# Neighbourhood attention: both heads of a pair in one step of TensorE, masked bias made per mask kind

**Trace summary.** The page is one execution under the profiler, slowest core; times in us unless marked ns, Lnnn a source line. Parts: engine busy times, 40 slices in busy tenths (PEclk is TensorE's granted clock), DMA queues, the critical chain, the costliest instruction groups (busy, mean ns, idle before and its releaser), DMA issues.

```text
span 2549.5 us, 34800 instructions
## 1 busy us (share of the span) xinstructions
PE 2396.9 (94%) x13485; PEld 1954.8 (77%) x13485; DVE 1016.7 (40%) x1530; ACT 881.0 (35%) x1507; POOL 994.7 (39%) x520
## 2 busy tenths in 40 slices
PE   6999989999999998999999999999977996999997
PEld 2777877888888886898887888887966586877766
DVE  3144152222222246532552422224995714245452
ACT  2433233222232324324553422233222633344442
POOL 1676336444354522223653444443451334211112
PEclk8999999999999999998999999999987987999998
DMA  7454214323333321113212333322221021211111
GB/s 254 132 149 124 83 50 139 100 77 100 98 116 91 115 68 58 59 53 64 22 14 76 100 91 96 93 91 67 83 67 42 1 67 50 67 42 42 42 34 42
DMA packets 75452, 201.26 MB, mean 79 GB/s; under 512 B 25520, under 2 KB 26800, under 8 KB 75312
## 3 DMA queue, kind: packets, MB, share of 16 engines
q1 hardware_dynamic: 71616, 194.54, 26.1%
q10 hardware_dynamic: 3696, 4.69, 0.5%
HBM read 195.53 MB, written 2.10 MB: 78 GB/s over the span
## 4 chain that ended last, share of the span: by engine, by line
PE 87%; DVE 8%; ACT 2%; issue 1%; POOL 1%; DMA 1%; ACTq 0%; DVEq 0%; SPq 0%; POOLq 0%
PE ps L1784 52%; PE ps L2207 5%; PE ps L1886 5%; DVE UC L1513 5%; PE ps L1798 3%; PE ps L1850 3%; PE ps L2048 3%; PE ps L2024 2%; PE ps L2251 2%; PE ps L2227 2%; PE ps L2032 2%; PE ps L1940 1%; PE ps L2238 1%; PE ps L1837 1%; PE ps L2252 1%
## 5 line engine op out<-in xcount | busy, mean ns | idle before, releaser
L676 POOL TENSOR_TENSOR WL<-raw,WH 128x1024 fp32r<-128x1024 f32 x342 | 837.2, 2458 | 1349.7 <-ACT WH L783 1349.0
L783 ACT ACTIVATE WH<-raw 128x1024 fp32r<-128x1024 f32 x342 | 351.5, 1051 | 541.0 <-PE ps L1784 501.7
L1784 PE MATMUL ps<-HH,WH 128*128 128x512 f32 (+2 forms) x1568 | 430.6, 341 | 14.0 <-DVE SGA L1534 6.1
L1784 PE MATMUL ps<-HL,WH 128*128 128x512 f32 (+2 forms) x1568 | 424.1, 337 | 0.0
L1784 PE MATMUL ps<-HH,WL 128*128 128x512 f32 (+2 forms) x1568 | 423.6, 337 | 0.0
L1784 PEld LDWEIGHTS ps<-HH,WH 128*128 128x128 f32 x1568 | 259.0, 191 | 56.3 <-issue 13.1
L1784 PEld LDWEIGHTS ps<-HL,WH 128*128 128x128 f32 x1568 | 255.6, 191 | 33.9 <-issue 1.4
L1784 PEld LDWEIGHTS ps<-HH,WL 128*128 128x128 f32 x1568 | 255.4, 191 | 32.7
L1784 PE MATMUL ps<-GH,WH 128*128 128x512 f32 (+1 forms) x896 | 266.5, 355 | 0.1
L1784 PE MATMUL ps<-GH,WL 128*128 128x512 f32 (+1 forms) x896 | 265.9, 355 | 0.0
L1784 PE MATMUL ps<-GL,WH 128*128 128x512 f32 (+1 forms) x896 | 265.9, 355 | 0.0
(11 more groups left out here) (241 smaller groups left out, 3639.3 us busy)
## 6 DMA issues: line engine op xcount, KB each, us to landing
raw<-stream SPq DMA_DIRECT2D x358, 512.0 KB, 3.6
XT<-xT ACTq DMA_DIRECT2D x1, 2048.0 KB, 14.0
out<-XT SPq DMA_DIRECT2D x8, 256.0 KB, 2.0
S<-rpb SPq DMA_DIRECT2D x64, 24.0 KB, 2.4
XT<-rpb SPq DMA_DIRECT2D x64, 24.0 KB, 2.3
V1s<-V SPq DMA_DIRECT2D x6, 256.0 KB, 4.6
XT<-ctxT ACTq DMA_DIRECT2D x1, 1024.0 KB, 17.2
con<-consts ACTq DMA_DIRECT2D x1, 561.0 KB, 6.9
```

What stands on the lines that cost most here:

```text
L676: nc.gpsimd.tensor_tensor(WL[:, slot, :], raw[:, slot, :], WH[:, slot, :].bitcast(F32), ALU.subtract).then_inc(lo_done[slot], 1)
L783: nc.scalar.activation(WH[:, slot, :], raw[:, slot, :], ACT.Copy).then_inc(hi_done[slot], 1)
L1784: ins = nc.tensor.matmul(pair(g)[:, cols], lhs, x[:, k, cols], start=first, stop=last)
```

**Old kernel.**

| what | value |
|---|---|
| time, median of 3 runs (lowest, highest) | 2587.41 us (2549.63, 2588.03) |
| profiled execution: its time, its span | 2551.34 us, 2549.5 us |
| attention loop, first to last TensorE instruction of it | 1176.8 to about 1347 us |
| TensorE busy in 1197 to 1323 us | all of it, granted clock 0.94, then 1.00 |
| ScalarE, one step: exponential (L958), copy of the transposes (L966) | 0.69 us, 0.59 us |
| VectorE, one step: bias (L1466), maximum (L1468), reciprocal (L1476) | 0.43, 0.69, 0.15 us |
| GpSimd: normalisation (L726), one masked bias (L696) | 1.04 us, 0.73 us |

**Reference program.**

```python
def row_block(r):
    ...
    s_loc = jnp.einsum('bwhd,brwchd->bhwrc', q_r, k_win).astype(jnp.float32) * scale
    s_loc = s_loc + jnp.transpose(bias, (0, 2, 1, 3)).astype(jnp.float32)[None]
    s_ctx = jnp.einsum('bwhd,bnhd->bhwn', q_r, k_ctx).astype(jnp.float32) * scale
    s = jnp.concatenate([s_loc.reshape(b, h, GRID_W, n_loc), s_ctx], axis=-1)
    p = jax.nn.softmax(s, axis=-1).astype(v.dtype)
    p_loc = p[..., :n_loc].reshape(b, h, GRID_W, kr, WIN_COLS)
    p_ctx = p[..., n_loc:]
    return (jnp.einsum('bhwrc,brwchd->bwhd', p_loc, v_win)
            + jnp.einsum('bhwn,bnhd->bwhd', p_ctx, v_ctx))
```

**Patch.** The order of the steps becomes pair, tile, head, so both heads of a pair are at the same tile. TensorE issues the scores of both heads alternately, and likewise their value products; transposes stay per head. Its order is now scores of pair step j, values of j-3, transposes of j-2. The probabilities get four buffers instead of three, the second buffer of the transposed ones moves to a new tile. GpSimd makes the masked biases by kind, for both heads at once: kinds 0 and 1 of pair m+1 at the third and seventh step of pair m, kind 2 of pair m+1 only at the second step of pair m+1 itself. SyncE's load of the next raw bias waits accordingly.

```diff
--- before.py
+++ after.py
@@ -274,6 +274,7 @@
 NA_BASE = [0, 8, 24, 32]
 NA_KIND = [0, 1, 1, 2]
 NA_WIDE = [16, 8, 0]
+NA_LAST = [0, 2, 3]
 
 NA_VT = [(0, 1), (6, 7), (7, 8), (2, 3)]
 
@@ -340,6 +341,7 @@
             V1s = sb("V1s", [P, 3, D], F32, s)
             QS1 = sb("QS1", [P, 2, 2, NX], F32R, s)
             KS1 = sb("KS1", [P, 2, 2, N1], F32R, s)
+            PT1 = sb("PT1", [P, NX], F32, s)
         with ExitStack() as s:
             HH3 = sb("HH3", [P, KT_D, NX], F32R, s)
             HL3 = sb("HL3", [P, KT_D, NX], F32R, s)
@@ -391,7 +393,7 @@
             return (ada_rows0[:, s, :], FT[:, s, 0:512])[layer]
 
 
-        NA_P, NA_PT = [S[:, i * 512:i * 512 + 512] for i in range(3)], [S[:, i * 512:i * 512 + 512] for i in (3, 4)]
+        NA_P, NA_PT = [S[:, i * 512:i * 512 + 512] for i in range(4)], [S[:, 2048:2560], PT1[:]]
         NA_BIAS = [S[:, 2560:2560 + 8 * WIDE].rearrange("p (k c) -> p k c", c=WIDE),
                    XT[:, :, NX + 192:NX + 192 + WIDE]]
         SWA_W = 2 * P + NM
@@ -404,7 +406,7 @@
         SB_PT = (S[:, 4 * N2 + 1:4 * N2 + 1 + 5 * P], PT4[:].rearrange("p t n -> p (t n)"))
 
         NA_MASKED = [XT[:, :, at:at + 96].rearrange("p r (a c) -> p r a c", a=3) for at in (NX, NX + 96)]
-        NA_STEPS = [(m, e, t) for m in range(KT_D) for e in range(2) for t in range(4)]
+        NA_STEPS = [(m, t, e) for m in range(KT_D) for t in range(4) for e in range(2)]
         SWA_STEPS = [(b, h) for b in range(5) for h in range(SWA_HEADS)]
         SB_STEPS = [(m, e, b) for m in range(KT_D) for e in range(2) for b in range(4)]
 
@@ -633,7 +635,7 @@
 
 
                 if h >= 2:
-                    sp.wait_ge(bias_done, 3 * (h - 1))
+                    sp.wait_ge(bias_done, 6 * (h // 2) - 1 + h % 2)
                 for r in range(8):
                     at = RPB_PAD + h * RPB_R * RPB_C + r * RPB_C - 16
                     src = bass.AP(rpb.tensor, at, [[1, 16], [RPB_C, 8], [1, WIDE]])
@@ -685,15 +687,15 @@
                     pool.wait_ge(post_t, KT_D * layer + m + 1)
                     nc.gpsimd.tensor_tensor(XT[:, m, 0:n], XT[:, m, 0:n], y[:, m, 0:n], ALU.add).then_inc(x_done, 1)
 
-            def mask_bias(h, kinds):
-
-                pool.wait_ge(bias_in[h % 2], 16 * 8 * (h // 2 + 1))
-                if h >= 2:
-                    pool.wait_ge(s_biased, 4 * (h - 1))
+            def mask_bias(m, a):
+
                 mask = c_("namask").rearrange("p (a c) -> p a c", a=3)
-                for a in kinds:
+                if m:
+                    pool.wait_ge(s_biased, 8 * (m - 1) + 2 * NA_LAST[a] + 2)
+                for e in range(2):
+                    pool.wait_ge(bias_in[e], 16 * 8 * (m + 1))
                     at = 16 - NA_WIDE[a]
-                    nc.gpsimd.tensor_tensor(NA_MASKED[h % 2][:, :, a, :], NA_BIAS[h % 2][:, :, at:at + 32],
+                    nc.gpsimd.tensor_tensor(NA_MASKED[e][:, :, a, :], NA_BIAS[e][:, :, at:at + 32],
                                             mask[:, a:a + 1, :].broadcast_to([P, 8, 32]), ALU.add).then_inc(bias_done, 1)
 
             def rotate(i):
@@ -716,12 +718,16 @@
             attention = (TILE["out2", 0] + 3) // 4
             split_tiles(first, attention)
 
-            mask_bias(0, range(3))
+            for a in range(3):
+                mask_bias(0, a)
             for k in range(NS):
-                if k % 4 < 3 and k // 4 + 1 < HEADS:
-                    mask_bias(k // 4 + 1, [k % 4])
+                m, j = k // 8, k % 8
+                if j in (2, 6) and m + 1 < KT_D:
+                    mask_bias(m + 1, j // 4)
+                if j == 1 and m:
+                    mask_bias(m, 2)
                 pool.wait_ge(r_done, k + 1)
-                p = NA_P[k % 3]
+                p = NA_P[k % 4]
                 r = small[:, 10 + k % 2:11 + k % 2]
                 nc.gpsimd.tensor_tensor(p, p, r.broadcast_to([P, 512]), ALU.mult).then_inc(p_norm, 1)
 
@@ -953,9 +959,9 @@
 
             def na_exp(k):
                 act.wait_ge(nmx_done, k + 1)
-                if k >= 3:
-                    act.wait_ge(pt_full, k - 2)
-                nc.scalar.activation(NA_P[k % 3][:, 0:512], ps[:, SCORE_BANK[k % 4], :], ACT.Exp,
+                if k >= 4:
+                    act.wait_ge(pt_full, k - 3)
+                nc.scalar.activation(NA_P[k % 4][:, 0:512], ps[:, SCORE_BANK[k % 4], :], ACT.Exp,
                                      bias=small[:, 4 + k % 4:5 + k % 4],
                                      accum_out=small[:, 8 + k % 2:9 + k % 2]).then_inc(p_done, 1)
 
@@ -1458,10 +1464,9 @@
                   .then_inc(qk_lo, 1)
 
             def na_scores(k):
-                m, e, t = NA_STEPS[k]
-                h = 2 * m + e
+                m, t, e = NA_STEPS[k]
                 dve.wait_ge(s_full, k + 1)
-                dve.wait_ge(bias_done, 3 * (h + 1))
+                dve.wait_ge(bias_done, 6 * m + 2 * NA_KIND[t] + e + 1)
                 s = ps[:, SCORE_BANK[k % 4], 0:256].rearrange("p (c r) -> p r c", r=GRID_R)
                 nc.vector.tensor_tensor(s, s, NA_MASKED[e][:, ::-1, NA_KIND[t], ::-1], ALU.add).then_inc(s_biased, 1)
                 dve.wait_ge(s_biased, k + 1)
@@ -2011,52 +2016,58 @@
             QK_PARTS = ((0, 0), (0, 1), (1, 0))
 
 
-            def na_s(k):
-                m, e, t = NA_STEPS[k]
-                if k >= 4:
-                    pe.wait_ge(p_done, k - 3)
+            def na_s(j):
+                m, t, _ = NA_STEPS[2 * j]
+                if j >= 2:
+                    pe.wait_ge(p_done, 2 * j - 2)
                 pe.wait_ge(qk_lo, m + 1)
-                rows = slice(64 * e, 64 * e + 64)
                 at = GRID_R * NA_BASE[t]
                 for to, first in ((0, at), (256, NX)):
                     for i, (a, b) in enumerate(QK_PARTS):
-                        q, key = QS1[rows, m % 2, a, t * P:(t + 1) * P], KS1[rows, m % 2, b, first:first + 256]
-                        ins = nc.tensor.matmul(ps[:, SCORE_BANK[k % 4], to:to + 256], q, key, start=(i == 0), stop=(i == 2))
-                ins.then_inc(s_full, 1)
+                        for e in range(2):
+                            rows = slice(64 * e, 64 * e + 64)
+                            q, key = QS1[rows, m % 2, a, t * P:(t + 1) * P], KS1[rows, m % 2, b, first:first + 256]
+                            ins = nc.tensor.matmul(ps[:, SCORE_BANK[(2 * j + e) % 4], to:to + 256], q, key,
+                                                   start=(i == 0), stop=(i == 2))
+                            if to and i == 2:
+                                ins.then_inc(s_full, 1)
 
             def na_t(k):
                 pe.wait_ge(p_norm, k + 1)
                 if k >= 2:
                     pe.wait_ge(pt_done, k - 1)
                 for i in range(4):
-                    ins = nc.tensor.transpose(ps[:, 3 + k % 2, i * P:(i + 1) * P], NA_P[k % 3][:, i * P:(i + 1) * P],
+                    ins = nc.tensor.transpose(ps[:, 3 + k % 2, i * P:(i + 1) * P], NA_P[k % 4][:, i * P:(i + 1) * P],
                                               c_("ident"))
                 ins.then_inc(pt_full, 1)
 
-            def na_pv(k):
-                m, e, t = NA_STEPS[k]
-                pe.wait_ge(pt_done, k + 1)
-                if k == 0:
+            def na_pv(j):
+                m, t, _ = NA_STEPS[2 * j]
+                pe.wait_ge(pt_done, 2 * j + 2)
+                if j == 0:
                     pe.wait_ge(v_shift, 16 * 6)
                 if m >= 2:
                     pe.wait_ge(o_ready, m - 1)
-                cols = slice((2 * m + e) * HD, (2 * m + e + 1) * HD)
-                o = ps[64 * e:64 * e + 64, 5 + m % 2, t * P:(t + 1) * P]
                 for i in range(4):
                     n = (NA_VT[t] + (4, 5))[i]
-                    val = V1[:, n, cols] if n < 6 else V1s[:, n - 6, cols]
-                    ins = nc.tensor.matmul(o, val, NA_PT[k % 2][:, i * P:(i + 1) * P], start=(i == 0), stop=(i == 3))
-                ins.then_inc(o_full, 1)
+                    for e in range(2):
+                        cols = slice((2 * m + e) * HD, (2 * m + e + 1) * HD)
+                        o = ps[64 * e:64 * e + 64, 5 + m % 2, t * P:(t + 1) * P]
+                        val = V1[:, n, cols] if n < 6 else V1s[:, n - 6, cols]
+                        ins = nc.tensor.matmul(o, val, NA_PT[e][:, i * P:(i + 1) * P], start=(i == 0), stop=(i == 3))
+                        if i == 3:
+                            ins.then_inc(o_full, 1)
 
             all_empty(GROUP["out2", 0])
             pe.wait_ge(qk_done, 16)
-            for k in range(NS + 5):
-                if k < NS:
-                    na_s(k)
-                if 3 <= k < NS + 3:
-                    na_t(k - 3)
-                if k >= 5:
-                    na_pv(k - 5)
+            for j in range(NS // 2 + 3):
+                if j < NS // 2:
+                    na_s(j)
+                if j >= 3:
+                    na_pv(j - 3)
```

(3 more changed lines are left out.)

**Estimate beforehand.** TensorE bounded the loop before; after, the raw bias reload closes a loop of some 22.5 us for eight steps against 20.1. Plus 15, minus 8 and 15 for the clock: about plus 20 us, 2605 us, range 2555 to 2648.

**Outcome.**

| | before | after |
|---|---|---|
| time, median | 2570.28 us (10 runs, 2549.2 to 2589.27) | 2606.04 us (10 runs, 2603.88 to 2608.8) |
| profiled span, mean granted clock | 2549.5 us, 0.959 | 2601.8 us, 0.933 |
| neighbourhood attention: its first product to the first of the output projection | 1176.8 to 1348.0, 171.3 us | 1173.5 to 1364.1, 190.6 us |
| sliding window attention of the second block: its first product to the output projection there | 1980.3 to 2046.9, 66.5 us | 1996.1 to 2098.3, 102.2 us |

A forecast was written before the change was run, and what follows sets the result against it.

The forecast's parts named there:

- The pieces named in the forecast (12, 0.73, 1.04 and 8): Neighbourhood loop, one turn in us: sixteen load issues and landing 12, mask 0.73, normalisation 1.04, pipeline until the following kind 2 about 8.
- plus 15, minus 8, plus 15: Neighbourhood loop, us: longer turn closing six times, plus 15; some 16 end steps running freely, minus 8; clock falls, 15.
- The way to 2650: Neighbourhood loop: clock falls at every stall and stays low, about 28 us a pair, plus 60 us; slower by over 2%: 0.22.

**Why the prediction was right, and where its parts were wrong.**

The main cause of the measured outcome has two parts. In the changed loop it is the reload of the raw biases: with two more raw buffers, and all else of the change, the neighbourhood loop fell from 190.6 to 138.7 us and the kernel from 2606.0 to 2553.3 us. The rest of the distance to the faster level of before is the granted clock of the sliding window loop, 600 us further on: 102.2 us at 0.50 against 66.5 us before. With 40 products added at its entry, which only keep TensorE busy, the changed kernel took 2569.4 us, 37 less.

- *Two heads side by side shorten TensorE's work; eight steps would take 16 us instead of 20.1, and the loop alone would be 25 to 30 us shorter.* Right: with the reload hidden eight steps took 15.3 us, and the loop 138.7 us against 171.3, 33 less. The value products of both heads take 1.09 us (1.2 to 2.0 forecast), the scores 0.98 (1.2 forecast). That it is alternation which brings it was the wrong part: with the reload hidden and each head's products issued as a block, the loop still took 148.2 us. Alternation is worth 9.5 of the 33 us; the other 23 came without it. Two heads issued one behind the other overlap too (both heads' values in 1.58 us instead of 2.04); what the rest of the change adds to that, such as the fourth probability buffer, no run separates.
- *Both raw buffers are held until one step before the next masks are wanted, so sixteen issues and a landing, 12 us, stand in the chain; a turn of eight steps takes 22.5 us, and 2 more by the clock.* Right: the turns take 24.0 us on average (loads begin at 1201.07 and, five turns on, at 1321.07), and in one turn the reload takes 12.9 us from the end of the mask to the landing. GpSimd's waits on raw biases rose from 11.6 to 73.9 us. The pieces named in the forecast (12, 0.73, 1.04 and 8) come to 21.8 and not 22.5, less than 1 us a turn.
- *The clock falls when TensorE idles some 6 us a pair, 15 us in all.* Right in kind: it idled 7 us and fell to 0.50 once a turn, and came back in the turn. The first double step after such a stall took TensorE about 2.4 us longer than one at 1.00 (in one turn: transposes 2.1 instead of 1.1 us, scores 1.65 instead of 0.98, values 1.8 instead of 1.0); how much of it the turn paid no run separates. The sum for this part of the program, plus 15, minus 8, plus 15, is plus 22, and the loop grew by 19.3 us. The way to 2650, a clock that stays low through the neighbourhood loop, didn't happen there.
- *Sum about plus 20 us, 2605 us.* The time was met at 2606, and that it was met so closely is luck. The sum started from 2587 us, the median of three runs, which is the upper of two levels that the kernel before has, and the changed kernel was at its own upper level in every run. From upper level to upper level the change costs 18 us, about what its own loop grew by, as the sum had it. Against the lower level, about 2551, it costs about 55, some 20 in its own loop and some 35 because the sliding window loop is at the low clock each time. That second term was missing: the sum ended at the loop that the change touches, and from a median of 2551 it would have given about 2571. That the two levels are this loop's clock is borne out by the 40 products at its entry: they removed the upper level from the kernel before too (2548 to 2563 us in 12 runs).
- That the later loop suffers by timing rather than by anything the paired loop leaves behind is supported by one kernel: the kernel before with 64 products ahead of its output projection, a plain delay of 12 us, took 2595 to 2601 us in all six executions. It isn't lateness itself, since the changed kernel with the reload hidden reached the loop 35 us earlier than before and was, by time and mean clock, at the low clock in nine executions of ten. In the traces the clock fell about 1 us after the loop's first product where it came back, and about 3.5 us after it in the five profiled kernels where it stayed low; why that decides it, if it does, wasn't found.

The Trainium skill, page "TensorE: Matmul & The Clock Gate", section "Part 3: Packing small matmuls — row/col tiling", says that products in different parts of the array run concurrently. The timelines agree: sixteen value records, of products 64 columns wide, took 1.09 us alternated, against 1.02 us for eight of a single head; twelve score records, of products with 64 rows, took 0.98 us, as long as six of a single head.

**What to carry to other kernels.**

When a step starts to serve two heads, its buffers are freed in twos as well: find the last use of a reloaded buffer and the first use of its next content, and put the whole transfer (issues and landing) between them. A double buffer by head parity is a single buffer once both heads move together. And look at the clock of every loop, also of the untouched ones behind. Where a kernel's time has two levels, compare level with level, and look for a loop whose clock falls at its entry: 40 products in the gaps there were worth 37 us here, four times what alternation was.

**What the runs showed of the hardware.**

- A loop whose clock falls at its entry can stay at the low clock although TensorE has records running all the time: 0.50 over 90 us, with 46.00 of the first 46 us busy, where the same loop in the kernel before was back at 1.00 after 8 us and held it for 46 us (45.74 us busy).
- Products of two heads overlap at the seam even when each head is issued as a block: the second head's first value product started beside the fifth of the first head's eight records, and both took 1.58 us instead of 2.04.
